# Compression laid inside the sparse input projections; masks built in layer 0's output projections

### Which function is being tuned?

```python
def compress_blocks(kv, pe, w1, w2):
    B, G, S, DK = kv.shape
    n_cmp = (S - CMP_BLOCK) // CMP_STRIDE + 1          # 63 blocks of 32 tokens, stride 16
    idx = CMP_STRIDE * np.arange(n_cmp)[:, None] + np.arange(CMP_BLOCK)[None, :]
    blocks = (kv[:, :, idx] + pe).reshape(B, G, n_cmp, CMP_BLOCK * DK)
    return jax.nn.gelu(blocks @ w1) @ w2

def nsa_mixer(h, pos, slopes, w_in, ...):
    proj = h @ w_in
    q, kc, vc, ks, vs, kw, vw, gates = jnp.split(proj, split_pts, axis=-1)
    ...
    k_cmp = rms_norm(compress_blocks(to_kv(kc), cmp_pe_k, cmp_w1_k, cmp_w2_k), k_norm_cmp)
    v_cmp = compress_blocks(to_kv(vc), cmp_pe_v, cmp_w1_v, cmp_w2_v)
    o_cmp, p_cmp = compressed_attention(q, k_cmp, v_cmp, pos, slopes)
    sel = select_blocks(p_cmp, S)
    ...
    g = jax.nn.sigmoid(gates)
    o = g[0] * o_cmp + g[1] * o_slc + g[2] * o_win
```

### What was edited?

`compress_and_mask` is gone. Its compression runs in `nsa_inputs`, between tiles: hidden matmuls after tile 1, output matmuls after tile 4, the turn of the keys after tile 7, with the small steps on DVE and ACT between. The block positions are no longer multiplied by the weights into a bias (64 matmuls); they are turned on PE in `second_norm` and added by DVE as it copies the compression keys and values out of PSUM, which ACT did before. In `second_norm` the weights of the compression columns load after four row tiles, spare matmuls (`spin`) fill PE's waits, and one more tile turns after the first half unit instead of before. The masks are made in layer 0's `project_out` in free room, stored to DRAM before the last tile and loaded when `compressed` starts. The sigmoid of the gates moves from the end of `nsa_inputs` to the start of `compressed`.

```diff
+                if masks:
+                    with nc.allow_non_contiguous_dma(reason="small, once"):
+                        masks.load(sp)
                 for t in range(TILES):
+                    if masks and t == TILES - 1:
+                        masks.store(sp)
...
+                if masks:
+                    sp.wait_ge(masks.stored, 32)
...
+                if masks:
+                    masks.hide(pool)
...
+                    if masks and t == 0:
+                        masks.begin_distances(dve)
+                    if masks and t < 4:
+                        masks.distances(dve, 2 * t)
+                        masks.distances(dve, 2 * t + 1)
+                    if masks and t == 4:
+                        masks.end_distances(dve)
...
-def copy_unit(act, source, cmp_pair, kind, half, copied):
+def take_unit(dve, source, pe_pair, cmp_pair, kind, half, copied):
 
     for g in range(KV_GROUPS):
-        part = source[g * HD:(g + 1) * HD, :]
-        act.activation(cmp_pair[0:HD, kind, g, half * BANK:(half + 1) * BANK], part, ACT.Copy).then_inc(copied, 1)
-        skip = 0 if half else CMP_HALF
-        act.activation(cmp_pair[HD:, kind, g, half * BANK + skip - CMP_HALF:(half + 1) * BANK - CMP_HALF],
-                       part[:, skip:], ACT.Copy).then_inc(copied, 1)
+        rows = slice(g * HD, (g + 1) * HD)
+        for part in range(2):
+            skip = CMP_HALF if part and not half else 0
+            n = (BANK - skip) // CMP_HALF
+            lo = half * BANK + skip - part * CMP_HALF
+            to = cmp_pair[part * HD:(part + 1) * HD, kind, g, lo:lo + n * CMP_HALF]
+            dve.tensor_tensor(to.rearrange("p (n l) -> p n l", l=CMP_HALF), source[rows, skip:].rearrange("p (n l) -> p n l", l=CMP_HALF),
+                              over(pe_pair[rows, kind, part, :].unsqueeze(1), (HD, n, CMP_HALF)), ALU.add).then_inc(copied, 1)
...
-                sp.dma_start(w_in[:, :, KC:KS], w_view[:, :, KC:KS]).then_inc(w_cmp_here, 16)
                 sp.wait_ge(whole, 1)
                 for t in range(TILES):
+                    if t == HALF_TILES:
+                        sp.dma_start(w_in[:, :, KC:KS], w_view[:, :, KC:KS]).then_inc(w_cmp_here, 16)
                     sp.dma_start(x_rows[:, t, :], x_view[:, t, :]).then_inc(x_here[t], 16)
...
+                pe.wait_ge(pe_here, 16 * POSITION_LOADS)
+                for kind in range(2):
+                    for part in range(2):
+                        at = (2 * kind + part) * CMP_HALF
+                        last = pe.transpose(unit[1][:, at:at + CMP_HALF], pe_rows[:, kind, part, :], ident[0:CMP_HALF, 0:CMP_HALF])
+                last.then_inc(pe_turned, 1)
+                spin(pe, ident, unit[0], 40)
+                for t in range(HALF_TILES):
                     turn_rows(t)
+                    spin(pe, ident, unit[0], 4)
                 for n in range(HALF_TILES):
                     half_unit(n // 2, n % 2)
-                    if n + 1 < HALF_TILES:
-                        turn_rows(HALF_TILES + 1 + n)
+                    turn_rows(HALF_TILES + n)
...
-                for kind in range(2):
-                    act.wait_ge(unit_done, kind + 1)
-                    copy_unit(act, unit[kind], cmp_pair, kind, 0, unit_copied)
...
+                def unit_half(kind):
+                    dve.wait_ge(unit_done, kind + 1)
+                    take_unit(dve, unit[kind], pe_pair, cmp_pair, kind, 0, unit_copied)
+
+                dve.wait_ge(pe_turned, 1)
+                dve.tensor_copy(pe_pair[:, :, :, :].rearrange("p k h l -> p (k h l)"), unit[1][:, 0:4 * CMP_HALF]).then_inc(pe_ready, 1)
+                dve.wait_ge(pe_ready, 1)
                 statistic(0)
                 for t in range(TILES):
                     if t + 1 < TILES:
                         statistic(t + 1)
                     copy_tile(t)
+                    if t == TILES - 2:
+                        unit_half(0)
+                unit_half(1)
...
+                def compress_hidden():
+                    pe.wait_ge(cmp_here, 16 * COMPRESSION_LOADS)
+                    pe.wait_ge(cmp_copied, 8)
+                    for k in range(2):
+                        for l in range(CMP_HALF):
+                            last = pe.matmul(hidden_ps[:, k * both:(k + 1) * both].rearrange("p (g n) -> p g n", g=KV_GROUPS),
+                                             w1[:, k, l, :], cmp_pair[:, k, :, l:l + CMP_STRIDE * (N_CMP - 1) + 1:CMP_STRIDE],
+                                             start=(l == 0), stop=(l == CMP_HALF - 1))
+                    last.then_inc(hidden_done, 1)
+
+                def compress_out():
+                    pe.wait_ge(gelu_ready, 1)
+                    for g in range(KV_GROUPS):
+                        at, mine = slice(g * HD, (g + 1) * HD), slice(g * N_CMP, (g + 1) * N_CMP)
+                        pe.matmul(out_ps[0:N_CMP, at], pre[:, 0, mine], w2[:, 0, :], start=True, stop=True)
+                        for half in range(2):
+                            last = pe.matmul(v_ps[half * HD:half * HD + N_CMP, at], pre[:, 1, mine], w2[:, 1, :], start=True, stop=True)
+                    last.then_inc(out_done, 1)
+
+                def compress_turn():
+                    pe.wait_ge(keys_ready, 2)
+                    for g in range(KV_GROUPS):
+                        last = pe.transpose(cmp_turn[:, g * HD:g * HD + N_CMP], twice_cmp[:, g, :], ident[0:N_CMP, 0:N_CMP])
+                    last.then_inc(cmp_turned, 1)
...
                 for t in range(N):
                     queries(t)
                     if t:
                         columns(t - 1)
                     keys_and_gates(t)
+                    if t == 1:
+                        compress_hidden()
+                    if t == 4:
+                        compress_out()
+                    if t == 7:
+                        compress_turn()
                 columns(N - 1)
...
+                def compress_sigmoid():
+                    act.wait_ge(cubic_ready, 1)
+                    act.activation(cube, cube, ACT.Sigmoid, scale=float(2 * np.sqrt(2 / np.pi))).then_inc(sig_ready, 1)
+
+                def compress_root():
+                    act.wait_ge(mean_ready, 1)
+                    act.activation(cmp_rstd[:, :], cmp_total[:, :], ACT.Sqrt).then_inc(cmp_rstd_ready, 1)
...
-                act.wait_ge(copied, 4 * N)
-                flat = gates[:, :, :, :].rearrange("p h r t -> p (h r t)")
-                act.activation(flat, flat, ACT.Sigmoid)
...
+                def compress_gelu():
+                    cmp_mine = Own(dve, cmp_own)
+                    dve.wait_ge(hidden_done, 1)
+                    dve.wait_ge(projected, 4)
+                    cmp_mine.link(dve.tensor_copy(pre, hidden_ps.rearrange("p (k n) -> p k n", k=2)))
+                    cmp_mine.link(dve.tensor_tensor(cube, pre, pre, ALU.mult))
+                    cmp_mine.link(dve.tensor_scalar(cube, cube, 0.044715, 1.0, ALU.mult, ALU.add))
+                    dve.tensor_tensor(cube, cube, pre, ALU.mult).then_inc(cubic_ready, 1)
+                    return cmp_mine
...
+                    take_unit(dve, kv_ps[kind], pe_pair, cmp_pair, kind, 1, cmp_copied)
                 for t in range(N):
+                    if t == 7:
+                        compress_place()
                     columns(t)
-
-
-def load_compression(eng, w1, w2, pe_cols, gain, here, A):
+                    if t == 1:
+                        cmp_mine = compress_gelu()
+                    if t == 2:
+                        dve.wait_ge(sig_ready, 1)
+                        dve.tensor_tensor(pre, pre, cube, ALU.mult).then_inc(gelu_ready, 1)
+                    if t == 4:
+                        compress_keys(cmp_mine)
+                    if t == 5:
+                        compress_scale(cmp_mine)
...
+    def store(self, sp):
+        sp.wait_ge(self.pool_done, 1)
+        sp.wait_ge(self.free_set, 1)
+        wide = CAUSAL_WIDTH + WINDOW_WIDTH
+        sp.dma_start(self.dram[:, 0:wide], self.all[:, 0:wide]).then_inc(self.stored, 16)
+        sp.dma_start(self.dram[:, wide:], self.tail).then_inc(self.stored, 16)
...
+    def distances(self, dve, t):
+        at, width = causal_at(t), (t + 1) * P
+        ends = slice(CMP_BLOCK - 1, SEQ, CMP_STRIDE)
+        dve.tensor_scalar(self.near[:, at:at + width], self.key[:, 0:width], self.query[:, t:t + 1], None,
+                          ALU.subtract).then_inc(self.dist, 1)
+        dve.tensor_scalar(self.near_cmp[:, t, :], self.key[:, ends][:, 0:N_CMP], self.query[:, t:t + 1], None,
+                          ALU.subtract).then_inc(self.dist, 1)
+        first = max(t + 1 - WIN_BLOCKS, 0) * P
+        dve.tensor_scalar(self.window[:, t, 0:width - first], self.key[:, first:width], self.query[:, t:t + 1], None,
+                          ALU.subtract).then_inc(self.dist, 1)
+        unused = WIN_BLOCKS * P - (width - first)
+        if unused:
```

(165 more changed lines are left out.)

202 lines of the change are left out of this document (24 added, 178 removed).

### What did one profiled run look like?

The page is one execution under the profiler, slowest core; times in us unless marked ns, Lnnn a source line. Parts: engine busy times, 40 slices in busy tenths (PEclk is TensorE's granted clock), DMA queues, the critical chain, the costliest instruction groups (busy, mean ns, idle before and its releaser), DMA issues. The chain is left out here.

```text
span 2387.0 us, 32733 instructions
## 1 busy us (share of the span) xinstructions
PE 2133.6 (89%) x12673; PEld 1484.2 (62%) x12673; DVE 952.4 (40%) x2273; ACT 726.3 (30%) x1791; POOL 475.1 (20%) x617
## 2 busy tenths in 40 slices
PE   6997759999999999959998748999999999999995
PEld 3444336655788888834555625666665568888883
DVE  3997864522511111211223576666662242211111
ACT  3014455511111111132111556676663111111110
POOL 0001003310112222100001444444442001222211
PEclk8998769999899999979998779999999998999997
DMA  5000011021679999963000000001002147999995
GB/s 203 0 0 0 0 62 37 19 92 70 259 247 358 372 371 362 305 210 62 0 1 9 1 0 10 11 10 54 10 10 74 62 161 278 358 364 370 368 356 134
DMA packets 91137, 338.51 MB, mean 142 GB/s; under 512 B 20464, under 2 KB 25607, under 8 KB 74406
## 3 DMA queue, kind: packets, MB, share of 16 engines
q1 hardware_dynamic: 72550, 269.27, 29.4%
q0 software_dynamic: 18432, 67.12, 10.9%
HBM read 284.46 MB, written 56.10 MB: 143 GB/s over the span
## 5 line engine op out<-in xcount | busy, mean ns | idle before, releaser
L1513 PEld LDWEIGHTS experts_gu_ps<-experts_x_cols,moew_gate 128*128 128x128 f32 x2048 | 243.5, 195 | 34.3 <-issue 34.3
L1513 PE MATMUL experts_gu_ps<-experts_x_cols,moew_gate 128*128 128x128 f32 x2048 | 244.3, 279 | 4.6 <-DVE experts_x_cols L1550 4.6
L1513 PE MATMUL experts_gu_ps<-experts_x_cols,moew_up 128*128 128x128 f32 x2048 | 239.1, 275 | 0.0
L1513 PEld LDWEIGHTS experts_gu_ps<-experts_x_cols,moew_up 128*128 128x128 f32 x2048 | 233.8, 192 | 0.0
L1524 PE MATMUL experts_y_ps<-moew_down,experts_hid 128*128 128x512 f32 x512 | 230.5, 593 | 2.0 <-DVE trunk_x_rows L1606 2.0
L1053 POOL TENSOR_SCALAR nsaatt_probs<-nsaatt_probs,nsaatt_inv,trunk_gates_or_logits 128x384 f32<-128x384 f32 (+7 forms) x256 | 182.0, 726 | 208.8 <-DVE nsaatt_inv L1078 208.8
L1599 DVE TENSOR_TENSOR experts_sig<-experts_gu_ps,experts_sig 128x256 f32<-128x256 f32 x64 | 27.2, 425 | 441.1 <-ACT experts_sig L1562 441.1
L1024 ACT ACTIVATE nsaatt_probs<-nsaatt_probs,nsaatt_bias 128x384 f32<-128x384 f32 (+7 forms) x256 | 169.0, 667 | 17.8 <-DVE nsaatt_bias L1073 17.7
L1453 POOL DMA_INDIRECT x_kept<-trunk_x_rows,moe_index x64 | 101.5, 1586 | 307.8 <-DVE trunk_x_rows L1606 247.9
L1524 PEld LDWEIGHTS experts_y_ps<-moew_down,experts_hid 128*128 128x128 f32 x512 | 92.5, 191 | 95.4 <-issue 95.4
L1562 ACT ACTIVATE experts_sig<-experts_gu_ps 128x256 f32<-128x256 f32 x64 | 24.7, 386 | 417.8 <-PE experts_gu_ps L1513 417.8
(11 more groups left out here) (378 smaller groups left out, 3255.6 us busy)
## 6 DMA issues: line engine op xcount, KB each, us to landing
moew_gate<-in_moe_w_gate_dram SPq DMA_DIRECT2D x64, 1024.0 KB, 7.2
moew_up<-in_moe_w_up_dram SPq DMA_DIRECT2D x64, 1024.0 KB, 11.5
moew_down<-in_moe_w_down_dram SPq DMA_DIRECT2D x64, 1024.0 KB, 14.9
trunk_x_rows<-in_x_dram SPq DMA_DIRECT2D x16, 512.0 KB, 4.8
x_kept<-trunk_x_rows SPq DMA_DIRECT2D x16, 512.0 KB, 2.6
h_rows<-out_h_rows SPq DMA_DIRECT2D x16, 512.0 KB, 2.6
trunk_x_rows<-x_kept SPq DMA_DIRECT2D x16, 512.0 KB, 6.8
l0b_w_in<-in_mix_w_in_dram SPq DMA_DIRECT2D x1, 5760.0 KB, 23.8
```

Of the source, the lines that this page charges most:

```text
L1513: last = pe.matmul(to, wm[:, c, half * P:(half + 1) * P], x_cols[:, s % 2, c, :], start=(c == 0), stop=(c == CHUNKS - 1))
```

### How long did it take before?

| | |
|---|---|
| Time, median of 3 | 2388.81 us (2388.07 to 2390.03) |
| Profiled execution | 2388.75 us, span 2387.0 us |
| PE busy | 2133.6 us, 89% |
| DVE, ACT, POOL busy | 952.4, 726.3, 475.1 us |
| Granted TensorE clock, mean | 0.935 |
| 1089 to 1302 us (sparse inputs) | PE busy 204.9 of 213 |
| 1302 to 1339 us (`compress_and_mask`) | PE 29.0 of 37, clock 0.68; DVE 15.6, POOL 14.9 |
| 1339 to 1410 us (compressed attention) | PE 41.9 of 71, ACT 56.0, DVE 49.8 |

### What was expected?

The prediction saw a chain of phases, each barrier waiting for its slowest engine, with TensorE bounding the projections. 37.9 - 8.5 + 2.5 + 0.5 - 5 = 27.4 us off 2388.81 gave 2361.5 us, range 2353 to 2370.

### What happened to the run time?

Change in run time: -0.44%.

The changed kernel takes 2379.37 us (median of 6 runs, 2378.05 to 2382.42), the kernel before 2389.42 us in the same comparison: a ratio of 0.9956, 95% interval 0.9946 to 0.9966. It is faster by 10 us, clear of noise, where 27 were forecast; the time lies above the stated range of 2353 to 2370.

The account below looks back on a forecast made before the run.

Parts of the forecast that it names:

- forecast at 8.5: In the sparse input projections: 64 hidden matmuls about 7.5 us, output and turn matmuls about 1, added to TensorE's stream.
- The compression phase and the sigmoid leave the path, 37.9 us less: Between sparse projections and compressed scores: the 38.3 us stretch goes, less about 0.4 for a phase's hand-over: minus 37.9.
- The position additions cost nothing: Position bias becomes additions on DVE, mostly idle there; DVE and ScalarE have slack, so no time was charged.
- The 64 hidden matmuls run at 0.117 us at full clock, about 7.5 us: In the projections: 0.22 us each was on a half clock; at full clock 32 take 3.74 us, 64 about 7.5.
- a way to a slower kernel: Mask transfers at quarter rate block some 35 us, strided hidden matmuls take 14, small masks 5 late: about 2400; slower 0.02.
- Output and turn matmuls, about 1 us: In the sparse input projections: the compression's output and turn matmuls add about 1 us to TensorE's stream.
- Second norm, 2.5 us less: Second norm: first half unit, 5.07 us on a slow clock, starts sooner and runs shorter; DVE's additions end it: minus 2.5.
- First scores 0.5 us sooner: At the first compressed scores: a warm clock, but waiting for the small masks: minus 0.5 us.
- The masks' store costs 5 us: End of layer 0's output projections: 5.9 MB at 352 GB/s need 16.8 us, to about 629.5, delaying routing: plus 5.

Follow-up runs that it names:

- the kernel with both edits: Against the changed kernel: position additions put before DVE's wait for the norm gains, and hidden matmuls reading neighbouring columns; 2359.98 us, ratio 0.9876.

### Why was the prediction wrong?

The forecast was faster by 27.4 us; measured were 10.1. **The main cause of what was measured: a phase of 36.2 us was taken out of the path, and 27.0 us of that came back as a longer projections phase, which TensorE already filled: 13.8 us by a wait of TensorE for DVE that had not been forecast, and 15.1 us by the matmuls that moved in, forecast at 8.5, less 1.8 us by the sigmoid that left its end.** Shown by runs: with only the position additions put ahead of DVE's wait for the norm gains the kernel took 2366.55 us, inside the forecast range of 2353 to 2370, and with the hidden matmuls reading neighbouring columns besides (which no longer computes the compression) 2359.98 us. That the last is near the forecast of 2361.5 is partly luck: the masks' store had been put 4.6 us too high, and the second norm and the first scores together 1.9 us too favourable.

- *The compression phase and the sigmoid leave the path, 37.9 us less.* Right. The phase was 36.2 us, and the end of the projections, from the last turn to the next phase's first matmul, shrank from 2.77 to 0.94 us with the sigmoid gone: 38.0.
- *The position additions cost nothing, since DVE is mostly idle.* This is the step that failed. DVE was idle at the head of the phase because its program stood at a wait for 20 small loads of norm gains, the last of which landed 33 us into DVE's wait; the additions had been written after that wait. The loads had been issued last, but the large weights, in by 1092 us, do not explain how late they were: from 1102 to 1116 us the DMA engines moved 20 GB/s at a share of 0.08. Why the small loads went so slowly was not tried. Idle time by a wait is not free time for what stands behind it. TensorE waited 11.36 us for them, and its keys after the wait took 9.28 us for 7.03, with a granted clock of 0.77 in that stretch: 13.6 us, and 13.8 counted by the starts of the matmuls. With the additions ahead of the wait they were done at 1106.0 us, 10 us before TensorE needed them, and the phase was 13.8 us shorter. The Trainium skill (TensorE: Matmul & The Clock Gate, the table at its head) calls VectorE's queue a strict FIFO; the trace agrees, since the data for the first additions were ready at about 1095 (the end of the first unit's matmuls) and they ran at 1121.37.
- *The 64 hidden matmuls run at 0.117 us at full clock, about 7.5 us.* Wrong by 6.3 us: they took 13.8. The step read 0.22 us each as the mark of half a clock, from a mean clock of 0.68 over the whole phase. That mean mixes the bias matmuls at 0.50 with the hidden ones at 0.89, and the trace before the change already shows these at one pace under 0.50 and under 1.00. At 1.00 throughout they take the same time, since their moving operand takes every 16th fp32 column: with neighbouring columns the same 64 took 7.38 us. With steps of 2 and 4 columns they started 0.114 and 0.224 us apart. The Trainium skill (SBUF — State Buffer, the note on cachelines in Door 1) puts lines of 16 bytes into the memory and asks for two accesses per line; by that rule, a step of 2 is free and one of 4 is not, and the traces agree. The same note of the Trainium skill names 4 fp32 as how far one can stride for free; read as a step of 4, the 0.224 us speak against it, and the measurement decides. The prediction had named strided hidden matmuls at 14 us as one part of a way to a slower kernel, but its sum had them at 7.5.
- *Output and turn matmuls, about 1 us.* Right: 0.7 for the output matmuls, and 0.6 at the end of the phase, where DVE copies the turned keys (0.59 us) ahead of the last tile's norm, for which TensorE waits.
- *Second norm, 2.5 us less.* 1.1 less. The first quarter of the compression projections there ran in 3.67 us for 5.07 and started 2.8 us earlier, but TensorE had one more tile to turn after it, and DVE's additions and the last columns end the phase about as late.
- *First scores 0.5 us sooner.* Not seen: the compressed attention takes 87.6 us for 87.5. Neither do the masks' reloads show in it; they are off the path, as forecast.
- *The masks' store costs 5 us.* Little of it came. Routing started 2.8 us later, counted from where the projections then stood (626.79 against 624.56, with the last tile 0.6 us ahead): 5.9 MB moved at 396 GB/s, not 352. Of that 0.4 us was left at the start of the second norm, less than single traces of one program differ there. With the store issued two tiles earlier, routing started 2.6 us sooner, and the kernel took 2378.99 us, no different from 2379.37. Most of the delay is made up in the routing: its 48 spare matmuls ran in 6.92 us against 8.29 and its last 16 index matmuls in 2.02 against 3.24, with a granted clock of 0.76 against 0.69 over that phase. Why the clock was higher there was not tried, and it was not so each time: in the trace of the kernel with both edits the routing took as long as before the change (35.1 us to the experts' first matmuls, against 35.0, and 33.3 after the change).

The sum by the measured terms: 38.0 - 13.8 - 15.1 + 1.1 - 0.4 = 9.8 us, against 9.9 between the two spans.

### What carries over to other kernels?

When work moves to an engine that looks idle, read what that idle time waits for, and put the work ahead of that wait in the engine's program: the same wait for late gains was free before the change and cost 13.8 us after it. When matmuls move from a slow stretch into a busy stream, take the granted clock of their own stretch, not the phase's mean, before counting on a faster rate, and look at the step of the moving operand. Work that is laid inside a phase bounded by the same engine comes back at its full length; the gain is only in what had been waiting beside it: here 38.0 us left the path, and 15.1 came back as matmuls.

### What did the runs show of the hardware that had not been expected?

- TensorE's fp32 matmuls of 126 columns started 0.112 us apart with neighbouring columns in the moving operand, 0.114 with a step of 2, 0.224 with 4 and 0.215 with 16, all at a granted clock of 1.00. With a step of 16 the pace was the same at 0.50.
- Bias matmuls with a single moving column took 13.78 / 64 = 0.215 us each at a granted clock of 0.50, as long as the hidden ones with 126 columns at a step of 16. A matmul's duration alone did not tell its clock. The bias matmuls ran at no other clock in these traces.
- An idle stretch of 11.4 us cost 2.25 us more after it ended: tile 0's 16 matmuls took 9.28 us for 7.03. The granted clock was 0.50 for the first 4 us of them.
- 20 broadcast loads of norm gains, 32 KB each and 0.64 MB in all, were issued from 1088 us on and the last landed at about 1119.6, with 20 GB/s moved at a DMA share of 0.08 from 1102 to 1116 us.
